# A new slab order in the RWKV projections and a new VectorE order in the output stage of a two-layer decoder step

**Profiler page.** The page is one execution under the profiler, slowest core; times in us unless marked ns, Lnnn a source line. Parts: engine busy times, 40 slices in busy tenths (PEclk is TensorE's granted clock), DMA queues, the critical chain, the costliest instruction groups (busy, mean ns, idle before and its releaser), DMA issues. The chain is left out here.

```text
span 2229.5 us, 51187 instructions
## 1 busy us (share of the span) xinstructions
PE 2012.7 (90%) x22040; PEld 1797.7 (81%) x22040; DVE 904.8 (41%) x1491; ACT 641.8 (29%) x1057; POOL 126.1 (6%) x167
## 2 busy tenths in 40 slices
PE   4789889998899999995799889999998899999995
PEld 3656557776899999994699759988944899999995
DVE  5323541223253433335943164445253353333334
ACT  2112434443142212222533333333120232212222
POOL 0001000340000000000000020000131000000000
PEclk7889999998999999997899989999885999999998
DMA  4012401783223232321222100001030222232321
GB/s 125 20 51 71 138 0 44 244 245 117 59 77 92 76 95 85 89 72 27 59 82 76 29 2 4 4 4 41 4 102 19 67 76 85 77 100 79 89 72 40
DMA packets 229240, 158.06 MB, mean 71 GB/s; under 512 B 12504, under 2 KB 221247, under 8 KB 228928
## 3 DMA queue, kind: packets, MB, share of 16 engines
q1 hardware_dynamic: 223412, 136.93, 20.8%
q0 software_dynamic: 5376, 18.36, 2.7%
q10 hardware_dynamic: 268, 0.08, 0.0%
HBM read 149.96 MB, written 5.34 MB: 70 GB/s over the span
## 5 line engine op out<-in xcount | busy, mean ns | idle before, releaser
L311 PE MATMUL ps<-ffn_xh,ffn_wh 128*128 128x280 f32 x1408 | 299.0, 294 | 18.0 <-DVE ffn_xl L1360 13.7
L311 PE MATMUL ps<-ffn_xh,ffn_wl 128*128 128x280 f32 x1408 | 297.2, 292 | 0.0
L311 PE MATMUL ps<-ffn_xl,ffn_wh 128*128 128x280 f32 x1408 | 296.3, 292 | 0.0
L311 PEld LDWEIGHTS ps<-ffn_xh,ffn_wh 128*128 128x128 f32 x1408 | 225.8, 190 | 19.0 <-issue 18.8
L311 PEld LDWEIGHTS ps<-ffn_xh,ffn_wl 128*128 128x128 f32 x1408 | 225.6, 190 | 0.0
L311 PEld LDWEIGHTS ps<-ffn_xl,ffn_wh 128*128 128x128 f32 x1408 | 224.6, 190 | 0.0
L1262 ACT CAST ffn_wh<-wa 128x1024 fp32r<-128x1024 f32 x88 | 91.3, 1041 | 208.0 <-PE ps L311 180.4
L311 PE MATMUL ps<-ffn_hid_h,ffn_wh 128*128 128x280 f32 x704 | 148.0, 291 | 0.0
L311 PE MATMUL ps<-ffn_hid_h,ffn_wl 128*128 128x280 f32 x704 | 147.6, 291 | 0.0
L311 PE MATMUL ps<-ffn_hid_l,ffn_wh 128*128 128x280 f32 x704 | 147.5, 291 | 0.0
L317 DVE TENSOR_TENSOR ffn_wl<-wa,ffn_wh 128x1024 fp32r<-128x1024 f32 x88 | 107.7, 1225 | 87.2 <-ACT ffn_wh L1262 87.2
(11 more groups left out here) (355 smaller groups left out, 3625.5 us busy)
## 6 DMA issues: line engine op xcount, KB each, us to landing
wa<-in_ffn_w_gate SPq DMA_DIRECT2D x44, 512.0 KB, 3.7
wa<-in_ffn_w_up SPq DMA_DIRECT2D x44, 512.0 KB, 3.7
arena<-in_cache SPq DMA_DIRECT2D x77, 160.0 KB, 3.4
wb<-in_ffn_w_down SPq DMA_DIRECT2D x16, 768.0 KB, 4.6
wb<-in_ffn_w_down SPq DMA_DIRECT2D x16, 640.0 KB, 4.3
arena<-in_cache POOLq DMA_DIRECT2D x63, 160.0 KB, 3.5
wb<-in_cache SPq DMA_DIRECT2D x40, 160.0 KB, 3.5
wb<-in_cache POOLq DMA_DIRECT2D x28, 160.0 KB, 3.6
```

Source lines behind the costliest of these rows:

```text
L311: mm = nc.tensor.matmul(dst[:, s, 0:HALF], a[:, c * width:(c + 1) * width], b[:, c, s * HALF:(s + 1) * HALF], start=first and n == 0, stop ...
```

**Timings so far.**

| | before |
|---|---|
| median of 3 runs | 2235.38 us (2231.09 to 2235.84) |
| the profiled execution | 2231.13 us, span 2229.5 us |
| busy: TensorE, VectorE, ScalarE, GpSimd | 90%, 41%, 29%, 6% |
| TensorE clock granted, mean | 0.942 |
| 1080 to 1100 us (RWKV projections) | TensorE busy 15.51 of 20 us, clock 0.83 |
| 1180 to 1220 us (the same, later) | TensorE busy 40 of 40 us, clock 0.96 |
| 1667 to 1674 us (output stage) | TensorE busy 6.87 of 7 us, clock 1.00 |
| 1690 to 1700 us (the same, later) | TensorE busy 7.42 of 10 us, clock 0.50 |

**Task.**

```python
h = rmsnorm(x, ln_mix)                       # D = 1024
z = h @ w_in                                 # layer 0: 1024 x 832
# layer 1
x_prev = concatenate([shift_prev[:, None], h[:, :-1]], axis=1)
xx = x_prev - h
xr, xw, xk, xv, xa, xg = h[None] + xx[None] * mix[:, None, None, :]
r, k, v = xr @ w_r, xk @ w_k, xv @ w_v       # 1024 x 1024 each
logw = -softplus(-(w0 + tanh(xw @ w1) @ w2)) - 0.5      # w1: 1024 x 64
a = sigmoid(a0 + (xa @ a1) @ a2)                        # a1: 1024 x 64
g = sigmoid(xg @ g1) @ g2                               # g1: 1024 x 160
...                                          # the recurrence gives y
y = (y - mu) * rsqrt(var + LNX_EPS) * lnx_w + lnx_b     # per head of 64
y = y + sum(r * k * r_k, axis=-1) * v
out = (y * g) @ w_o
```

**Patch.** It has four parts. In the norm of both mixers, VectorE and ScalarE split the first two weight slabs between gathering the squares and inverting their sum, and not after the norm. The differences xx are made chunk by chunk by GpSimd as the norm's chunks come. The six mixtures come in the order r, w, k, a, g, v with their slabs in that order (eight slabs each for r, k and v, one or two for the small ones), where the three small matrices came first; the split of some slabs is placed inside a mixture, and a mixture starts when the chunks before it are used. In the output stage VectorE takes the gate of chunk m - 1 before the scaling of chunk m, and TensorE waits for all scalings before its last products.

```diff
-            def vector(self, dve):
-                self.gather(dve)
+            def vector(self, dve, gathered=False):
+                if not gathered:
+                    self.gather(dve)
...
                     mm = split_product(ps[0:width, 2 * u:2 * u + 2], self.wh[n % 2], self.wl[n % 2], xh, xl, c, c == 0, c == chunks - 1, width)
+                    if used is not None and c + 1 < chunks:
+                        mm.then_inc(used, 1)
                 mm.then_inc(self.slab_done, 1)
...
-                norm.scalar(act)
+                norm.squares(act)
                 for m in range(2):
                     cut.cut_high(act, m, 0, DC * P)
+                norm.roots(act)
...
-                norm.vector(dve)
+                norm.gather(dve)
                 for m in range(2):
                     cut.cut_low(dve, m, DC * P)
+                norm.vector(dve, gathered=True)
...
-        MIX_OF = [1, 4, 5, 0, 2, 3]
-        SMALL = [("rwkv_w1", 0, 64, 0, 0), ("rwkv_a1", 0, 64, 1, 1), ("rwkv_g1", 0, 128, 2, 2), ("rwkv_g1", 128, 32, 2, 3)]
+        MIX_OF = [0, 1, 2, 4, 5, 3]
+        SLABS = [("rwkv_w_r", j * P, P, 0) for j in range(DC)] + [("rwkv_w1", 0, 64, 1)]
+        SLABS += [("rwkv_w_k", j * P, P, 2) for j in range(DC)] + [("rwkv_a1", 0, 64, 3)]
+        SLABS += [("rwkv_g1", 0, 128, 4), ("rwkv_g1", 128, 32, 4)] + [("rwkv_w_v", j * P, P, 5) for j in range(DC)]
...
+        opens = {6: 2, 8: 3, 15: 4, 17: 5}
+        between = {1: {1: 2, 5: 3}, 2: {4: 9}, 3: {4: 11}, 4: {4: 18}, 5: {4: 20}}
...
+            @block.gpsimd
+            def _(pool):
+                pool.wait_ge(shift_kept, 1)
+                for c in range(DC):
+                    pool.wait_ge(norm.done, c + 1)
+                    hs = hT[:, c, TP:T].rearrange("p (b t) -> p b t", t=DS)
+                    xs = xx[:, c, TP:T].rearrange("p (b t) -> p b t", t=DS)
+                    nc.gpsimd.tensor_scalar(xx[:, c, 0:1], hT[:, c, 0:1], -1.0, None, ALU.mult).then_inc(differed, 1)
+                    nc.gpsimd.tensor_tensor(xs[:, :, 0], shiftT[:, c], hs[:, :, 0], ALU.subtract).then_inc(differed, 1)
+                    nc.gpsimd.tensor_tensor(xs[:, :, 1:DS], hs[:, :, 0:DS - 1], hs[:, :, 1:DS], ALU.subtract).then_inc(differed, 1)
+                    nc.gpsimd.tensor_tensor(xx[:, c, 1:TP], hT[:, c, 0:TP - 1], hT[:, c, 1:TP], ALU.subtract).then_inc(differed, 1)
...
-                norm.vector(dve)
-                dve.wait_ge(norm.done, DC)
...
-                nc.vector.tensor_tensor(xx[:, :, 1:TP], hT[:, :, 0:TP - 1], hT[:, :, 1:TP], ALU.subtract).then_inc(differed, 1)
...
+                norm.gather(dve)
+                for n in range(2):
+                    cut.cut_low(dve, n, cols(n))
+                norm.vector(dve, gathered=True)
 
                 def mix(rnd):
                     j = MIX_OF[rnd]
-                    if rnd >= 2:
-                        dve.wait_ge(cut.slab_done, used_after[rnd])
                     for c in range(DC):
+                        if c in between.get(rnd, {}):
+                            cut.cut_low(dve, between[rnd][c], cols(between[rnd][c]))
+                        if rnd == 0:
+                            dve.wait_ge(differed, 4 * (c + 1))
+                            dve.wait_ge(norm.done, c + 1)
+                        elif rnd >= 2 and c + 1 < DC:
+                            dve.wait_ge(mix_used, (rnd - 2) * (DC - 1) + c + 1)
+                        elif rnd >= 2:
+                            dve.wait_ge(cut.slab_done, last_slab[rnd - 2] + 1)
...
+                pe.wait_ge(scaled, DC)
                 for n in range(DC):
                     cut.multiply(pe, n, 0, DC, gated_h, gated_l, (gated_low, 0) if n == 0 else None)
...
                 for m in range(DC + 2):
+                    if 1 <= m < DC + 1:
+                        gate(m - 1)
                     if m < DC:
                         dve.wait_ge(var_spread, m + 1)
                         nc.vector.scalar_tensor_tensor(out=split(yv[:, m]), in0=split(yv[:, m]), scalar=vcol("lnx_w", m),
                                                        in1=halves(SPREAD_AT[m % 2]), op0=ALU.mult, op1=ALU.mult).then_inc(scaled, 1)
-                    if 1 <= m < DC + 1:
-                        gate(m - 1)
                     if m >= 2:
                         low(m - 2)
```

More of the change, by code:

```diff
@@ L334, in cut_low, with multiply @@
                 take_low(self.wl[n % 2][:, 0:cols], wa.buf[n % 4][:, 0:cols], self.wh[n % 2][:, 0:cols]).then_inc(wa.used[n % 4], 1)
-            def multiply(self, pe, n, at, chunks, xh, xl, x_low=None, width=P):
+            def multiply(self, pe, n, at, chunks, xh, xl, x_low=None, width=P, used=None):
                 u = n % 4
@@ L1437, in program, with cols @@
         cut = Split("rkv", w_turns[0:2], w_turns[2:4], 0)
-        MIX_OF = [1, 4, 5, 0, 2, 3]
-        SMALL = [("rwkv_w1", 0, 64, 0, 0), ("rwkv_a1", 0, 64, 1, 1), ("rwkv_g1", 0, 128, 2, 2), ("rwkv_g1", 128, 32, 2, 3)]
+        MIX_OF = [0, 1, 2, 4, 5, 3]
+        SLABS = [("rwkv_w_r", j * P, P, 0) for j in range(DC)] + [("rwkv_w1", 0, 64, 1)]
+        SLABS += [("rwkv_w_k", j * P, P, 2) for j in range(DC)] + [("rwkv_a1", 0, 64, 3)]
+        SLABS += [("rwkv_g1", 0, 128, 4), ("rwkv_g1", 128, 32, 4)] + [("rwkv_w_v", j * P, P, 5) for j in range(DC)]
+        NSLAB = len(SLABS)
+        round_of = [rnd for _, _, _, rnd in SLABS]
+        first_slab = [round_of.index(rnd) for rnd in range(6)]
+        last_slab = [NSLAB - 1 - round_of[::-1].index(rnd) for rnd in range(6)]
+        opens = {6: 2, 8: 3, 15: 4, 17: 5}
+        between = {1: {1: 2, 5: 3}, 2: {4: 9}, 3: {4: 11}, 4: {4: 18}, 5: {4: 20}}
+        cut_between = [n for at in between.values() for n in at.values()]
+        mix_used = sem("mix_used")
+        def cols(n):
+            return DC * SLABS[n][2]
         with nc.Block(no_gpsimd_drain=True) as block:
@@ L1444, in _, with load @@
             def _(sp):
+                def load(n):
+                    name, a, m, _ = SLABS[n]
+                    wa.load(sp, n % 4, wa.view(n % 4, DC, m), w[name][0].rearrange("(c p) n -> p c n", p=P)[:, :, a:a + m], n // 4)
+                sp.dma_start(shift_rows[0:DB], w["state_shift"][0]).then_inc(shift_in, 16)
+                for n in range(4):
+                    load(n)
                 sp.dma_start(con[:, LATER:LATER + NLATER], w["con_later"]).then_inc(later_in, 16)
-                sp.dma_start(shift_rows[0:DB], w["state_shift"][0]).then_inc(shift_in, 16)
-                for u, (name, a, n, _, _) in enumerate(SMALL):
-                    wa.load(sp, u, wa.view(u, DC, n), w[name][0].rearrange("(c p) n -> p c n", p=P)[:, :, a:a + n], 0)
                 sp.wait_ge(last_kept, 1)
@@ L1451, in _ @@
                 sp.dma_start(o["s_shift"][0], last_rows[1:1 + DB]).then_inc(last_out, 16)
[L1452 to L1455, removed]
+                for n in range(4, NSLAB):
+                    load(n)
                 sp.wait_ge(last_out, 32)
                 sp.wait_ge(later_in, 16)
-            SLABS = len(SMALL) + 3 * DC
-            small_cols = [n for _, _, n, _, _ in SMALL]
-            cols = [DC * n for n in small_cols] + [DC * P] * (3 * DC)
             @block.tensor
@@ L1475, in _ @@
                 mm.then_inc(last_turned, 1)
-                for u, (_, _, n, rnd, _) in enumerate(SMALL):
-                    if u == 1:
+                for n in range(NSLAB):
+                    if n == 1:
                         pe.wait_ge(last_kept, 1)
[L1479 to L1483, removed]
+                    rnd = round_of[n]
+                    cut.multiply(pe, n, 0, DC, mix_h[rnd % 2], mix_l[rnd % 2],
+                                 (mix_low, rnd * DC) if n == first_slab[rnd] else None, SLABS[n][2],
+                                 mix_used if rnd < 4 and n == last_slab[rnd] else None)
             @block.scalar
             def _(act):
-                norm.scalar(act)
-                act.wait_ge(last_turned, 1)
-                nc.scalar.copy(last_rows[0:1 + DB].rearrange("p (s n) -> p s n", s=2), ps[0:1 + DB, 3:5]).then_inc(last_kept, 1)
+                norm.squares(act)
+                for n in range(2):
+                    cut.cut_high(act, n, 0, cols(n))
+                norm.roots(act)
                 def high(rnd):
                     for c in range(DC):
+                        if c in between.get(rnd, {}):
+                            cut.cut_high(act, between[rnd][c], 0, cols(between[rnd][c]))
                         act.wait_ge(blended, rnd * DC + c + 1)
@@ L1497, in keep @@
                     act.wait_ge(cut.slab_done, n + 1)
[L1498 to L1502, removed]
-                    else:
[L1504 to L1510, removed]
+                    name, a, width, _ = SLABS[n]
+                    src = ps[0:width, 2 * (n % 4):2 * (n % 4) + 2, 0:HALF]
+                    if n == 0:
+                        act.wait_ge(last_out, 32)
+                    if name == "rwkv_w1":
```

(22 more changed lines are left out.)

**Predicted.** TensorE, waiting for VectorE's operands and at half clock after such gaps, sets the end of the three changed stretches; 22 us (projections), 2 (attention's first stage) and 22 (output stage) make 46 us: 2189 us, range 2177 to 2207.

**Outcome.** The kernel now needs 1.7% less time.

The changed kernel takes 2192.31 us (median of 4 runs, 2191.48 to 2200.62) against 2234.23 us for the kernel before: a ratio of 0.9832, 95% interval 0.9814 to 0.9850. That is 41.9 us less, where 46 were forecast. The profiled executions differ by 2229.5 - 2189.8 = 39.7 us of span.

What follows compares the result with a forecast made beforehand.

Steps and rivals of the forecast that it cites:

- Output stage, forecast 22 us: Output stage: VectorE's gate no longer waits behind a scaling and the clock returns; 22 us saved, the 2.3 us wait left in.
- six steps that fall from 8.75 to about 4 us: Output stage: six steps of 8.75 us each fall to about 4 us without gaps, at the returned clock.
- The term for the gaps: Output stage: in each of six steps the gate product waits 1.60 us for VectorE's gate; removing this takes 10 us.
- without gaps within a few microseconds: Output stage: gate products, 0.74 us a pair early and 1.30 at half clock, should regain the clock within a few microseconds.
- RWKV projections, forecast 22 us: RWKV projections: most mixtures hide under eight-slab matrices; products end at 1060 + 174 + 5 = 1239 instead of 1261, 22 us saved.
- the first slab 5 us beyond its 6.2: RWKV projections: the first mixture does not hide under products and costs about 5 us beyond its slab.
- the cost of GpSimd in a slower VectorE: RWKV norm and first mixture: VectorE slows beside GpSimd (subtraction 1.42 us against 0.73), so products still start near 1060.
- the 27 us that it called starvation: RWKV projections: 201 us of products less 174 us of slabs; four small products each wait for a VectorE mixture.
- Attention's first stage, forecast 2 us: Attention's first stage: two weight splits of 1.23 us leave the path behind the norm, 2 us saved.
- The strongest way to the other side: Whole kernel: norm and first mixture 15 us longer, projections starve, half clock stays, only 12 us gained: 2239 us; slower 0.02.

**Why the prediction was right, and where its terms were off.**

The main cause of the 41.9 us: two waits of TensorE for VectorE were taken away by reordering, and in the output stage the half clock that came with the wait. With the old order of the output stage put back alone the kernel took 2218.19 us; with the old order of slabs put back alone 2212.66 us; against 2192.31 us for the whole change. By their ratios the two orders are worth 24 and 22 us; some 2 us in attention's first stage come to that, and 6.9 us go off for the work moved to GpSimd, which is about the whole. In the traces the output stage lost 22.0 us, the RWKV projections 17.5 and attention's first stage 2.0.

- **Output stage, forecast 22 us, measured 22.0: right mechanism, by way of the clock; the exact number is in part luck.** The gate no longer waits behind a scaling that itself waits for the spread product, and the clock came back. The forecast's terms do not add up to its 22 us: six steps that fall from 8.75 to about 4 us would give 28.5. The trace of before has five such steps. They went from 43.8 to 20.1 us together, 23.7 less; the stretch ahead of them grew by 1.2 us, since half clock began sooner there, and a new wait for all scalings ahead of the output products cost the other 0.5. The term for the gaps, "6 x 1.6 = 10 us", was mis-sized: one of the six waits is the first one, of 2.3 us, which stays; the other five sum to 8.0 us. The clock is the larger part: with the old order kept and five idle products (their results are not read) put into each wait, at full clock (1.00 in the window) a step took 5.57 us instead of 8.75, and the time came down to 2196.77 us, some 20 us below the same order with the gaps open.
- **That the clock returns "without gaps within a few microseconds": not assured.** It did so in the profiled execution of the changed kernel, after some 6 us at half clock. With the differences moved back to VectorE and the output stage untouched, the profiled execution stayed at 0.50 for over 35 us of gap-free products, and six executions fell into 2180 to 2185 and 2200 to 2208 us. What decides it is open. One of the changed kernel's four executions, 2200.62 us at a mean clock of 0.946 against 0.950 to 0.952, looks alike, but was not traced. What brings the fall is shown: with the 2.3 us wait filled with idle products as well, the kernel with the differences on VectorE took 2178.4 to 2183.2 us in all five executions, at 1.00 in the window. The Trainium skill ("TensorE: Matmul & The Clock Gate", section "What's actually happening") says of the clock that "activity releases the throttle"; the changed kernel's trace agrees (0.50, then 1.00 after 6 us), and the 35 us at 0.50 differ from it.
- **RWKV projections, forecast 22 us, measured 17.5: right mechanism, with two terms off that largely cancel.** Putting matrices of eight slabs between the mixtures does hide them: the stage's waits for mixtures and splits, 17.2 and 5.1 us before, are 6.3 and 2.8 after. The forecast kept the start of the products (31.5 us behind the stage's first squares), gave the first slab 5 us beyond its 6.2, and each other slab 6.23, in sum some 211 us. Measured were 26.4 us to the first product, 18.5 for the first slab and 170.3 for the other 27, in sum 215.2. So the first slab cost 12.3 us beyond its products and not 5: the first mixture ran at GpSimd's pace of 2.6 us a chunk where VectorE's own is 1.4, and with those waits in it TensorE stayed at half clock until the slab's end (0.50 in the window to 1060 us, 0.54 in the next). With the differences on VectorE the first slab took 9.8 us. The products starting 5.1 us earlier, which the forecast put at nothing, paid for most of the excess; that is luck. The other 27 slabs, forecast at 168.2, waited 2.8 us for splits.
- **What the forecast misread in that stage.** It sought the cost of GpSimd in a slower VectorE, but VectorE was hardly slowed: eight norm operations took 6.60 us beside GpSimd instead of 5.79, while a subtraction of 527 columns on GpSimd took 1.59 us beside them instead of 1.06. Not all of the 27 us that it called starvation were waits: behind the first product the waits before sum to 15.5 us (17.2 - 6.8 + 5.1); the rest goes with a clock below 1.00, as the 0.83 at 1080 to 1100 us. And the four small slabs share three mixtures.
- **How much GpSimd costs.** With the differences on VectorE, and in both kernels the clock of the output stage kept up by idle products, the kernel was 6.9 us faster than with GpSimd (2179.47 against 2186.39 us). So moving them to GpSimd in these small pieces, one of the four parts of the change, costs time; the slab order pays for it.
- **Attention's first stage, forecast 2 us: right.** Its last products start at 85.0 us instead of 87.0, by two splits of 1.2 us moved ahead of the norm's end; all seven traces with this part have 84 to 85 us. It was not run alone.
- **The strongest way to the other side** (GpSimd makes norm and first mixture 15 us longer, projections starve as before, half clock stays in the output stage, 2239 us) did not come. Its last part did in the 2200.5 us execution of the kernel with the differences on VectorE, and cost about 20 us there.

**What to carry to other kernels.**

When an engine's queue holds an operation that is ready behind one that must wait for TensorE, and TensorE waits for the ready one, swapping the two is worth more than the gap: look at the granted clock behind the gap, since here gaps of 1.6 us in a step of 8.75 went with a half clock that cost 3.2. Put the products with the most work per prepared operand first, so that each next operand is prepared under them. Work moved to an idle engine sets the pace if the critical chain reads its results piece by piece: price it with its small instructions, not by its large one.

**What the runs showed of the hardware.**

- A wait of 2.27 us between dense products was enough for the granted clock to fall from 1.00 to 0.50, that is from 2.4 to 1.2 GHz; with idle products in it the clock stayed at 1.00 in all three traces. Waits of 1.60 us in each 8.75 us went along with 0.50 for over 40 us.
- Behind the same wait, the clock returned after 7 to 8 us of gap-free products in two kernels' traces (the changed one, and the one with the old slab order) and had not come back after 35 us in another's, with the same instructions. In all three traces that reached the output products at half clock it came back within them, after some 1 us in the kernel before, 3 with the old order of the output stage and 5 with the differences on VectorE. Whether the kind of product matters was not tested.
- GpSimd took 0.77 us for a subtraction of 8 columns and 0.72 us for one of 24, against 1.06 us for 527. The Trainium skill ("GPSIMD Engine Reference", section "2.1 Instruction dispatch") describes a dispatch by software for each instruction, at "tens of cycles". These rows do not show that it is what takes the time: the one-column product beside them took 0.20 us.
- Where VectorE and GpSimd ran beside each other, the slower one was not always VectorE. In the output stage before, VectorE's subtraction took 1.42 us, with GpSimd's addition begun ahead of it at 1.37; after, with VectorE first, 0.73 and 1.79 us. Apart from each other they took 0.73 and 1.36.
